# Own tokens and their rotation taken out of resident tiles by GpSimd, instead of two loads

## The diff under test

`x_tok` and `c_turn_own` are no longer loaded. GpSimd reads the core's first token index into a register and copies, out of each resident chunk of x by feature, the own tokens into `x_own` (four runs of 16, in reverse order), then makes that part of `h`; it copies the own columns of the full rotation table into `turn_own` in the same way. The steps of `q_b` wait for `h` chunk by chunk. The squares for the own RMS are taken from `x_own` on ScalarE, summed over features on VectorE and by a matmul, ahead of and behind the last step of `q_b`. The own x is added to `out0` and `out1` by eight TensorE matmuls of `x_own` with the identity into each accumulator, instead of by VectorE.

```diff
@@ own_step of the plan
+        if u == 0 and k == KT - 1:
+            self.emit("own_scale")
         self.emit("own", u, k)
...
             self.hold = True
+            if u == 0:
+                self.emit("own_rms")
             self.emit("unit_out", u)
@@ make_plan
-            for name in ("gains", "halves", "x_tok"):
+            for name in ("gains", "halves"):
                 plan.emit("load", name)
-            plan.dma += 1.3
-            job(0.0, "own_scale")
-            plan.emit("own_turn")
-            job(0.0, "own_rms")
...
             job(0.0, "turn_spread")
-            plan.chain(*[(4.0, "decay_made", pair) for pair in range(PAIRS)])
+        if k == CHUNKS - 1:
+            plan.chain(*[(2.0, "decay_made", pair) for pair in range(PAIRS)])
@@ sync
-                    elif what == "x_tok":
-                        sp.dma_start(x_row[:, :, :], x_tok).then_inc(row_landed, 16)
...
-                        sp.dma_start(turn_own[:, :, :], c_turn_own).then_inc(turn_landed, 16)
@@ gpsimd
+            first = pool.value_load(own_first.bitcast(mybir.dt.int32), min_val=0, max_val=P - PER)
+            for c in range(CHUNKS):
+                s, part = S_OF["xT", c], slice(2 * c, 2 * c + 2)
+                raw_wait(pool, s)
+                tokens = raw_of(s).rearrange("p (f t i) -> p f t i", f=2, i=P)[:, :, :, bass.ds(first, PER)]
+                pool.tensor_copy(x_own[:, part, ::-1].rearrange("p f (t i) -> p f t i", i=PER), tokens).then_inc(own_taken, 1)
+                pool.wait_ge(own_taken, c + 1)
+                pool.tensor_tensor(h[:, part, :], x_own[:, part, :], gmix_col[:, part].unsqueeze(2).broadcast_to([P, 2, OWN]),
+                                   ALU.mult).then_inc(h_ready, 1)
+            for i, (full, spread) in enumerate(((cos_sb, cos_spread), (sin_sb, sin_spread))):
+                pool.wait_ge(turn_landed, 32)
+                pool.wait_ge(spread, 1)
+                positions = full.rearrange("p (t i) -> p t i", i=P)[:, :, bass.ds(first, PER)]
+                pool.tensor_copy(turn_own[:, i, ::-1].rearrange("p (t i) -> p t i", i=PER), positions).then_inc(turn_taken, 1)
@@ tensor
+            def add_own(acc, i):
+
+                for q in range(4):
+                    for w in range(2):
+                        pe.matmul(acc[w * OWN:(w + 1) * OWN, q * P:(q + 1) * P], x_own[:, i * NH + 2 * q + w, :], ident,
+                                  start=q == 0, stop=False)
...
-                    if operand == "h":
-                        pe.wait_ge(h_ready, 2)
-                    elif operand == "p":
+                    if operand == "p":
...
+                if name == "q_b" and k % 2 == 0:
+                    pe.wait_ge(h_ready, k // 2 + 1)
+                if name[:3] == "out" and k == 0:
+                    add_own(acc_of(u), int(name[3]))
...
-                    for u in range(2):
-                        turn_row(x_row[:, u, :], own_turn_banks[u]).then_inc(own_turned, 1)
                 elif kind == "own_rms":
-                    pe.wait_ge(own_squared, 1)
+                    pe.wait_ge(own_folded, 2)
                     pe.wait_ge(eyes_made, 3)
-                    pe.wait_ge(h_ready, 2)
-                    pe.matmul(turn_bank[:, 0:1], join, own_ss[:, :], start=True, stop=True).then_inc(own_summed, 1)
+                    pe.matmul(turn_bank[:, 0:1], own_squares[:, :, :].rearrange("p u t -> p (u t)"), ones[:, 0:1], start=True,
+                              stop=True).then_inc(own_summed, 1)
@@ scalar
-                    act.wait_ge(row_landed, 16)
-                    act.activation(x_junk[:, :, :], x_row[:, :, :], ACT.Square, accum_out=own_ss[:, :]).then_inc(own_squared, 1)
+                    act.wait_ge(own_taken, CHUNKS)
+                    act.activation(nat[:, :, :].rearrange("p u c -> p (u c)"), x_own[:, :, :].rearrange("p k t -> p (k t)"),
+                                   ACT.Square).then_inc(own_squared, 1)
@@ vector
-                elif kind == "own_turn":
-                    dve.wait_ge(gains_landed, 16)
-                    for u in range(2):
-                        part = slice(u * NH, (u + 1) * NH)
-                        dve.wait_ge(own_turned, u + 1)
-                        dve.tensor_tensor(h[:, part, :], blocks(own_turn_banks[u][:, :]),
-                                          gmix_col[:, part].unsqueeze(2).broadcast_to([P, NH, OWN]), ALU.mult
-                                          ).then_inc(h_ready, 1)
+                elif kind == "own_scale":
+                    dve.wait_ge(own_squared, 1)
+                    dve.tensor_reduce(own_squares[:, 0, :], nat[:, :, :].rearrange("p u (k t) -> p t u k", t=OWN), AX.XY, ALU.add
+                                      ).then_inc(own_folded, 1)
+                    dve.wait_ge(own_folded, 1)
+                    dve.tensor_copy(own_squares[:, 1, :], own_squares[:, 0, :]).then_inc(own_folded, 1)
...
-                        dve.tensor_tensor(x1[:, i, :], x_row[:, i, :], acc, ALU.add).then_inc(x1_ready, 1)
+                        dve.tensor_copy(x1[:, i, :], acc).then_inc(x1_ready, 1)
```

More of the change, by code:

```diff
@@ L64 @@
 X_SLOTS, PARTS_RING, EXTRA_SLOTS = 8, 2, 4
-LONG = {"own_turn": 1.5, "own": 0.87, "keys": 5.6, "fold": 1.2, "scores_a": 3.85, "ctx": 3.7, "val": 0.9,
+LONG = {"own": 0.87, "keys": 5.6, "fold": 1.2, "scores_a": 3.85, "ctx": 3.7, "val": 0.9,
         "unit_turn": 0.65, "x_turn": 0.55, "scores_b": 1.0, "turn_b": 0.6, "turn_a": 0.55, "x_rms": 2.0, "y_turn": 0.6}
@@ L139, in own_step @@
         u, k = self.own.pop(0)
+        name, _, steps = UNITS[u]
+        if u == 0 and k == KT - 1:
+            self.emit("own_scale")
         self.emit("own", u, k)
-        name, _, steps = UNITS[u]
         if k == steps - 1:
             self.hold = True
+            if u == 0:
+                self.emit("own_rms")
             self.emit("unit_out", u)
@@ L440, in shape_constants, with hybrid_block @@
     log_gamma = np.repeat(np.log(gamma).astype(f).reshape(PAIRS, 2).T, OWN, axis=0)
-    turn = np.stack([cos, sin], axis=1)
-    cols = np.concatenate([log_gamma, position], axis=1)
+    first = np.full((P, 1), PER * core, np.int32).view(f)
+    cols = np.concatenate([log_gamma, position, first], axis=1)
     halves = np.repeat(np.eye(2, dtype=f), OWN, axis=1)
-    return {"c_onehot": onehot, "c_mask": mask, "c_turn": np.ascontiguousarray(np.stack([cos[:DH // 2], sin[DH // 2:]])), "c_turn_own": np.ascontiguousarray(turn[:, :, pos]),
+    return {"c_onehot": onehot, "c_mask": mask, "c_turn": np.ascontiguousarray(np.stack([cos[:DH // 2], sin[DH // 2:]])),
             "c_cols": cols, "c_halves": halves}
-def hybrid_block(nc, w_stream, x_t, x_tok, p_own, cols, g_final, rel_bias, c_onehot, c_mask, c_turn, c_turn_own,
+def hybrid_block(nc, w_stream, x_t, p_own, cols, g_final, rel_bias, c_onehot, c_mask, c_turn,
                  c_halves, out):
@@ L510, in hybrid_block @@
     h, h_at = place("h", [P, KT, OWN])
-    x_row, _ = place("x_row", [P, 2, CH])
+    x1, x1_at = place("x1", [P, 2, CH])
+    x_own = overlay(x1_at, 4 * KIB)("x_own", [P, KT, OWN])
     t_ga, gates_at = place("t_ga", [P, 2, CH])
@@ L540, in hybrid_block @@
     m_f, x1_f = over_tail("m_f", [P, KT, OWN]), over_tail("x1_f", [P, KT, OWN])
-    x1, x2, x2_g = x_row, t_gb, ple
+    x2, x2_g = t_gb, ple
     result, out_row = x2_g[:, :, :].rearrange("p u c -> p (u c)"), out.rearrange("p u c -> p (u c)")
@@ L545, in hybrid_block @@
     junk = over_pB("junk0", [P, CH]), over_pB("junk1", [P, CH])
-    x_junk = overlay(decay_at, 8 * KIB)("x_junk", [P, 2, CH])
     key_position, unseen = decay[:, 2, :], decay[:, 3, :]
@@ L553, in hybrid_block @@
     ones, _ = place("ones", [P, P])
-    cols_sb, _ = place("cols_sb", [P, 2 * KT + PAIRS + 1])
+    cols_sb, _ = place("cols_sb", [P, 2 * KT + PAIRS + 2])
     gmix_col, gple_col, log_gamma = cols_sb[:, 0:KT], cols_sb[:, KT:2 * KT], cols_sb[:, 2 * KT:2 * KT + PAIRS]
-    own_position = cols_sb[:, 2 * KT + PAIRS:]
+    own_position, own_first = cols_sb[:, 2 * KT + PAIRS:2 * KT + PAIRS + 1], cols_sb[0:1, 2 * KT + PAIRS + 1:]
     turn_own, _ = place("turn_own", [P, 2, OWN])
@@ L559, in hybrid_block @@
     eps_col, _ = place("eps_col", [P, 1])
-    own_ss, _ = place("own_ss", [P, 1])
+    own_squares, _ = place("own_squares", [P, 2, OWN])
     inv_own, _ = place("inv_own", [P, 1])
@@ L583, in hybrid_block @@
         fold_banks = fold_bank, turn_bank
-        own_turn_banks = turn_bank, score_bank
         moba = bank[0][:, :], bank[1][:, 0:WIDTH[1]], bank[2][:, 0:WIDTH[2]], bank[1][:, WIDTH[1]:CH]
@@ L592, in hybrid_block @@
         raw_landed = {slot: sem(f"raw_landed{slot}") for slot in sorted({slot for slot, _ in LANDS.values()})}
-        gains_landed, row_landed, own_turned = sem("gains_landed"), sem("row_landed"), sem("own_turned")
+        gains_landed, own_taken, own_folded = sem("gains_landed"), sem("own_taken"), sem("own_folded")
+        turn_taken = sem("turn_taken")
```

(41 more changed lines are left out.)

## The program it belongs to

```python
D_MODEL, SEQ, N_HEADS, HEAD_DIM = 2048, 512, 8, 128
h = rms_norm(x, g_mix)
q_a, k_a, v_a, z_a, q_b, k_b, v_b, z_b, g_a, g_b = jnp.split(h @ w_in, split_at, axis=-1)
y_a = moba_attention(q_a, k_a, v_a, rel_bias) * silu(z_a)     # softmax attention, T5 bias
y_b = retention(q_b, k_b, v_b) * silu(z_b)                    # q_b, k_b rotated by position
merged = sigmoid(g_a) * (y_a @ w_a) + sigmoid(g_b) * (y_b @ w_b)
x = x + merged @ w_out
x = x + sigmoid(rms_norm(x, g_ple) @ w_ple_gate) * (p @ w_ple_proj)
return rms_norm(x, g_final)
```

## Where the time went without the edit

| what | value |
|---|---|
| time, median of 3 runs | 498.28 us (497.55 to 500.03) |
| time of the profiled execution | 497.8 us |
| its span on the slowest core | 495.7 us (cores 492.6 to 495.7) |
| mean granted TensorE clock of the cores | 0.994 to 0.999 |
| PE, DVE, ACT, POOL busy | 459.5, 146.2, 146.9, 18.7 us |
| bytes moved by DMA on the core | 159.59 MB, mean 322 GB/s |

### Profiler output for the unedited kernel

One profiled execution on the slowest core, in us unless ns is written; L12 is line 12 of the kernel. 1 busy time (PEld: TensorE's weight loads), 2 busy tenths in 40 slices (PEclk: granted clock), 3 DMA queues, 4 the chain that ended last, 5 costly groups with the idle time before them and its releaser, 6 DMA issues.

```text
span 495.7 us, 7230 instructions; the slowest of 8 cores (492.6 to 495.7 us)
## 1 busy us (share of the span) xinstructions
PE 459.5 (93%) x3034; PEld 276.2 (56%) x3034; DVE 146.2 (30%) x231; ACT 146.9 (30%) x245; POOL 18.7 (4%) x19
## 2 busy tenths in 40 slices
PE   0999999899999997999999989999999899999864
PEld 0856564473555563776666527888888433333322
DVE  2546424954330327322232282100000112011012
ACT  3635436514320342223222144223332300001013
POOL 4000000081000000000000000000000000000000
PEclk9999999999999998999999999999999999999999
DMA  8999999999999999999999999999999999999991
GB/s 221 341 330 322 329 339 330 327 331 341 315 330 340 337 314 334 340 325 317 345 345 301 337 345 342 304 344 337 330 318 337 344 313 336 345 340 300 345 330 75
DMA packets 44791, 159.59 MB, mean 322 GB/s; under 512 B 5284, under 2 KB 5670, under 8 KB 44760
## 3 DMA queue, kind: packets, MB, share of 16 engines
q1 hardware_dynamic: 44600, 158.93, 97.0%
q10 hardware_dynamic: 160, 0.21, 0.1%
HBM read 158.58 MB, written 0.54 MB: 321 GB/s over the span
## 4 chain that ended last, share of the span: by engine, by line
PE 79%; DMA 9%; DVE 6%; ACT 3%; issue 2%; SPq 0%; DVEq 0%; ACTq 0%
PE bank L826 31%; PE bank L816 12%; PE bank L817 11%; PE bank L818 11%; DMA raw<-in_w_stream 7%; PE bank L954 6%; PE bank L898 2%; PE bank L988 2%; DMA cols_sb<-in_cols 1%; PE bank L961 1%; ACT k_swap L1229 1%; DVE slot L1330 1%; DVE slot L1324 1%; PE bank L1025 1%; PE bank L827 1%
## 5 line engine op out<-in xcount | busy, mean ns | idle before, releaser
L826 PE MATMUL bank<-raw,h 128*64 128x512 f32 x256 | 119.1, 604 | 0.8 <-ACT t_ga L1183 0.8
L827 PE MATMUL bank<-raw,h 128*64 128x512 f32 x256 | 119.1, 604 | 0.0
L826 PEld LDWEIGHTS bank<-raw,h 128*64 128x64 f32 x256 | 32.3, 137 | 60.5 <-issue 58.8
L816 PE MATMUL bank<-slot,slot 128*128 128x512 f32 x128 | 52.4, 410 | 14.0 <-DVE slot L1330 14.0
L1324 DVE SCALAR_TENSOR_TENSOR slot<-raw,cols_sb,slot 128x512 fp32r<-128x512 f32 x48 | 35.0, 770 | 54.5 <-ACT slot L1131 54.5
L817 PE MATMUL bank<-slot,slot 128*128 128x512 f32 x128 | 50.7, 396 | 0.0
L818 PE MATMUL bank<-slot,slot 128*128 128x512 f32 x128 | 50.6, 395 | 0.0
L1131 ACT ACTIVATE slot<-raw,cols_sb 128x512 fp32r<-128x512 f32 x48 | 32.0, 716 | 55.0 <-PE bank L818 48.3
L1330 DVE TENSOR_TENSOR slot<-raw,slot 128x1024 fp32r<-128x1024 f32 x24 | 30.7, 1279 | 59.1 <-ACT slot L1136 58.6
L816 PEld LDWEIGHTS bank<-slot,slot 128*128 128x128 f32 x128 | 24.5, 192 | 30.2 <-issue 23.8
L826 PE MATMUL bank<-raw,x_f 128*64 128x256 f32 (+1 forms) x96 | 32.0, 461 | 7.4 <-DMA raw<-in_w_stream 6.9
(11 more groups left out here) (166 smaller groups left out, 588.4 us busy)
## 6 DMA issues: line engine op xcount, KB each, us to landing
raw<-in_w_stream SPq DMA_DIRECT2D x291, 512.0 KB, 18.7
raw<-in_x_t SPq DMA_DIRECT2D x8, 512.0 KB, 15.3
x_row<-in_x_tok SPq DMA_DIRECT2D x1, 512.0 KB, 8.5
raw<-in_w_stream SPq DMA_DIRECT2D x2, 256.0 KB, 17.5
out<-ple SPq DMA_DIRECT2D x1, 320.0 KB, 2.5
turn_sb<-in_c_turn SPq DMA_DIRECT2D x2, 128.0 KB, 16.9
table<-bias_row SPq DMA_DIRECT2D x8, 32.0 KB, 12.3
out<-ple ACTq DMA_DIRECT2D x1, 192.0 KB, 2.8
```

Source lines behind the costliest of these rows:

```text
L816: pe.matmul(acc, st_hi, mv_hi, start=first, stop=False)
L826: pe.matmul(acc[0:OWN, :], st, left, start=first, stop=last)
L827: return pe.matmul(acc[OWN:P, :], st, right, start=first, stop=last)
```

## Timing with the edit

Run time stayed within half a per cent, down by 0.42%.

The changed kernel takes 0.9958 of the time before (95% interval 0.9941 to 0.9975), which of 498.28 us is 496.2 us: 2.1 us less, between 1.2 and 2.9. In 8 of its 11 executions, and in none of the kernel before beside them, some cores had a granted TensorE clock near 0.93 and the time was 515.0 to 517.9 us (the plain median is 516.03 us); nothing here shows why, so the ratio compares the others, 495.84, 495.96 and 496.88 us against 497.50 to 500.03 us.

The account below looks back on a forecast made before the run. The prediction took the stream of loads to bound the kernel: 0.59 MB less at 333 GB/s saves 1.8 us, so 498.3 - 1.8 = 496.5 us, between 494.3 and 498.9, with moved engine work costing nothing at the end.

Parts of the forecast that it names:

- What bounds the kernel: Whole kernel: the stream of loads bounds it, with DMA engines busy in every slice but the last.
- The sum: Whole stream: 0.59 MB fewer loads at 333 GB/s, 1.8 us, lets the last block land earlier: 498.3 - 1.8 = 496.5 us.
- The wait behind the last query step: End of the first query unit: TensorE waits once for ScalarE's square and VectorE's sum, 2 to 4 us, without draining DMA.
- The work taken off TensorE and VectorE early: Early in the kernel: TensorE loses eight transposes, 1.0 us, VectorE two scalings, 1.3 us; no effect at the end.
- The identity matmuls near the end: Near the end: sixteen matmuls take at most 4.4 us, where TensorE catches up with the stream, before it idles for data.
- GpSimd's copies: Late in the first key pass: the small copies should be done before their chunk's query steps.
- The strongest way to the other side: Before 350 us: new wait and late GpSimd copy delay TensorE 4 us, stream loses more: about 500.5 us; slower had 0.13.

## Review

### Why the prediction was right

**What bounds the kernel.** The prediction said that the stream of weight blocks bounds it, by a DMA share of 1.00 even where TensorE has idle time. That held at the full clock. In the kernel before, 1.57 MB added to the stream made it 5.0 us longer by the cores' spans (5.6 us by the times), and 7.7 us of work added to TensorE, 4.3 us of it at 76 us and 3.4 us from 418 us on, made it 0.1 to 0.6 us longer.

**The sum.** It had one term: 0.59 MB less at 333 GB/s, 1.8 us, hence 496.5 us. The measured ratio of 0.9958 (0.9941 to 0.9975) gives 496.2 us, a gain of 2.1 us, and 1.8 lies in the interval. The main cause of the gain is that the DMA engines have 0.58 MB less to move. It is shown by taking only the two loads out of the kernel before and leaving all its other work: 0.9967 (0.9953 to 0.9980), with core spans 1.8 us shorter. The rest, 0.5 us between the two ratios, is inside their intervals. How large the gain is stays open within about 1 us: by the median of the cores' spans at the full clock the changed kernel is at 493.1 us, and the kernel before, measured at other times, at 494.3 and 494.4. That the forecast came within 0.3 us of the measured time is closer than these runs can tell.

The Trainium skill, "HBM Reference", section "Specifications (TRN2)", says that the two cores of a domain share its bandwidth, some 358 GB/s each when both stream. Here all eight stream, and the windows of 10 us and more between 20 and 475 us of one core of the changed kernel show 327 to 339 GB/s with full DMA engines, below that figure; the measurement decides. The added 1.57 MB in 5.0 us are about 315 GB/s.

**The wait behind the last query step.** The prediction had TensorE stop there for 2 to 4 us for the square and the sum. This step was wrong: TensorE did not wait there. ScalarE squares at 62.5 us, VectorE has the sum at 66.0 us while TensorE is in the last step of the first key pass (63.7 to 69.4 us), and TensorE takes it at 70.4 us, directly behind the last step of `q_b`. What was overlooked is that `own_scale` stands ahead of the last query step in every engine's order, and that ScalarE and VectorE run a key step ahead of TensorE.

A delay came on another way, which the prediction did not have. The scale of the own tokens is now known only behind the last step of `q_b`, so ScalarE's copy of that unit starts at 71.6 instead of 70.3 us, and its load of a function table for `decay`, 1.28 us, stands at 78.8 us, close ahead of work that TensorE needs, instead of at 62.4 us. ScalarE starts on the products of the second key step of the second pass at 87.0 instead of 85.5 us, and TensorE waits 2.9 instead of 1.8 us for them. How much of this each of the two makes is not shown; the steps of `decay` were moved as well. It cost nothing at the end that these runs can show: work added to TensorE on purpose at 76 us made it 2.6 us late at 112 us, more than the 1.1 us of the change, and with 3.4 us more near the end that kernel was 0.1 to 0.6 us longer.

**The work taken off TensorE and VectorE early.** The prediction put no gain on it, and none came. Although eight transposes (1.0 us) are gone, TensorE finished the first query unit at about the same time (70.2 us before, 70.4 after, on core 6), and at 112 us it was late by the wait just told. On that core its first matmul stands at 12.79 us after and 12.01 us before, since ScalarE waited for the gains for 6.50 instead of 5.73 us; this start lies between 11.2 and 12.8 us from core to core, in both kernels.

**The identity matmuls near the end.** The bound was 4.4 us, 16 times the 272 ns of a transpose. That count was half of what the trace has, 32 records of 273 ns, so as a bound it was wrongly made; but by their records four of them run at a time where two transposes did (16 records in 1.04 us against 8 in 1.03), and they took 1.04 us for `out0` and as much for `out1`, about 2 us. They stand at 416 to 426 us, where TensorE has no idle time, and 3.4 us of matmuls added at that place on purpose did not reach the end. VectorE's copy of the result (692 ns) takes as long as its addition did (686 ns).

**GpSimd's copies.** They were to be done before their query steps. Of all waits of TensorE for them one is left, 0.3 us.

**The strongest way to the other side** was that new waits push TensorE back by 4 us and the stream then loses more than it gained, 500.5 us. In the changed kernel TensorE was 1.1 us late at 112 us in the mean of six cores, and at 388 us it was no longer late. The 2.6 us made on purpose did not reach the end either, which fits blocks issued 18 us before they land: slots that come free a little late still find the DMA engines busy. A delay of 4 us at that place was not measured.

### What to carry to other kernels

Where the DMA share is 1 in every stretch and TensorE idles for data near the end, price a change by the bytes it takes out of the stream (here 3.2 us per MB, from loads added in the second key pass), and take the work of the engines as free up to the idle time that the last stretches show. A small tensor that can be cut out of one already resident is worth about its own transfer time: look for such copies, but expect 0.4% from 0.4% of the bytes. When a sum or a root moves to a later place, follow also the engine that makes it: here TensorE met no wait for the sum, and one of 1.1 us more further on, behind ScalarE. Check by taking the loads away alone, with constants in their place, before the rearranged engine work is written.

### What the runs showed of the hardware that was not expected

GpSimd and VectorE hold each other up in some pairs of operations that both read SBUF. In the timeline of the changed kernel's core 6 (start us, us, engine):

```profile
15.15 1.30 DVE L1344 TENSOR_TENSOR slot<-raw,slot 128x1024 fp32r<-128x1024 f32 x1
15.45 1.26 POOL L809 TENSOR_TENSOR h<-x_own,cols_sb 128x128 f32<-128x128 f32 x1
16.38 1.42 DVE L1351 TENSOR_TENSOR x_sq<-x_sq 128x1024 f32<-128x1024 f32 x1
16.66 1.28 POOL L807 COPY x_own<-raw 128x128 f32 x1
18.02 0.40 POOL L809 TENSOR_TENSOR h<-x_own,cols_sb 128x128 f32<-128x128 f32 x1
18.36 0.29 POOL L807 COPY x_own<-raw 128x128 f32 x1
```

With VectorE in a two-input operation the same GpSimd copy takes 1.28 us instead of 0.29, and the product 1.26 instead of 0.40, each ending 0.1 to 0.3 us after VectorE's operation does. At 38.05 us it is VectorE that starts second, 0.01 us behind a product of GpSimd, and its `x_sq` takes 1.47 us where the median is 1.23. This agrees with the Trainium skill, "SBUF — State Buffer", section "Summary: rules for kernel authors", by which the later of the two is blocked while VectorE has two SBUF inputs and GpSimd reads SBUF. It was harmless here: TensorE waited for the copies for 0.3 us in all.

What a lower clock does to such a kernel is seen within one execution, of the changed kernel with its loads back: core 0 (first row) against core 4 (second), from 100 to 180 us.

```profile
100.00:180.00 80.00, 79.68 (x296) 43.02 (x296) 28.06 (x37) 17.63 (x30) 11.77 (x8) 0.81 0.96 302
```

```profile
100.00:180.00 80.00, 79.27 (x352) 43.92 (x352) 25.59 (x34) 18.89 (x32) 11.82 (x8) 1.00 1.00 333
```

A granted clock of 0.81, which stands in each 10 us of the stretch and lies between the two levels of 1.2 and 2.4 GHz, leaves 296 matmul records where the full clock has 352. The DMA share falls to 0.96, and the cores' spans were 513.1 and 494.4 us. TensorE is busy in both, but at this clock the stream is no longer full, so all that is said above of free engine work was shown for the full clock alone. Whether the change has a part in bringing the lower clock on is open.
